# Expert weights of a mixture-of-experts stage loaded in another order of the contraction dimension

### What is the reference?

```python
def hier_moe(h, w_rg, b_rg, w_re, b_re, w_gate, w_up, w_down):
    b, t, d = h.shape
    xf = h.reshape(b * t, d)
    ...
    y = jnp.zeros((b * t, d), f32)
    for e in range(N_EXPERTS):
        hid = jax.nn.silu(xf @ w_gate[e]) * (xf @ w_up[e])     # w_gate, w_up: (32, 1024, 128)
        y = y + combine[:, e:e + 1] * (hid @ w_down[e]).astype(f32)   # w_down: (32, 128, 1024)
    return y.astype(h.dtype).reshape(b, t, d)
```

### What does the change do?

Both layouts compute the same sums over the 1024 rows of a weight; they differ in which rows form one piece of the contraction. Before, partition p holds rows 8p to 8p+7 of `w_gate[e]` and `w_up[e]`: one run of 4096 bytes in HBM and in SBUF for each partition and matrix. After, partition p holds rows p, 128+p, ..., 896+p: eight runs of 512 bytes for each partition and matrix, which land beside each other in `e_raw` as [gate 128 | up 128] for each piece. With that the moving operand of a hidden matmul is one run of 256 elements where it was two of 128, and the transposes read 128 neighbouring elements of `e_rows` where they read every eighth. The down weights, the sizes, the counts of instructions and the waits stay as they are.

```diff
-            w_gate = a["w_gate_2"][0].rearrange("e (p k) n -> p e k n", k=KC)
-            w_up = a["w_up_2"][0].rearrange("e (p k) n -> p e k n", k=KC)
+            w_gate = a["w_gate_2"][0].rearrange("e (k p) n -> p (e k) n", p=P)
+            w_up = a["w_up_2"][0].rearrange("e (k p) n -> p (e k) n", p=P)
...
                 if kind == HIDDEN:
-                    one = bass.ds(group * PER_GROUP + n, 1)
-                    parts = ((e_raw[m][:].rearrange("p k n -> p (k n)")[:, 0:D], w_gate[:, one, :, :]),
-                             (e_raw[m][:].rearrange("p k n -> p (k n)")[:, D:2 * D], w_up[:, one, :, :]))
+                    rows_of = bass.ds((group * PER_GROUP + n) * KC, KC)
+                    parts = ((e_raw[m][:, :, 0:P], w_gate[:, rows_of, :]), (e_raw[m][:, :, P:UC], w_up[:, rows_of, :]))
...
-                    by_rest = e_rows[:, n % 2, :].rearrange("p (q k) -> p k q", k=KC)
-                    block_of = by_rest[:, k] if kind == ROWS else X[:, k, n * P:(n + 1) * P]
+                    block_of = e_rows[:, n % 2, k * P:(k + 1) * P] if kind == ROWS else X[:, k, n * P:(n + 1) * P]
...
-                by_k = [w[m][:].rearrange("p a b -> p (a b)").rearrange("p (s k n) -> p k s n", s=2, k=KC) for w in (e_wh, e_wl)]
                 for kc in range(KC):
                     mm = triple(ps[:, hidden_bank(g), 0:UC], e_xh[:, tile % 2, kc], e_xl[:, tile % 2, kc],
-                                by_k[0][:, kc], by_k[1][:, kc], kc == 0, kc == KC - 1)
+                                e_wh[m][:, kc], e_wl[m][:, kc], kc == 0, kc == KC - 1)
```

### What does the profiler show before the change?

How to read it: one execution, slowest core, us unless ns; L and a number is a source line. 1 busy time by engine, 2 the same in 40 slices (tenths; PEclk the granted TensorE clock), 3 DMA queues, 4 the chain that set the end, 5 groups by cost and what they waited for, 6 DMA issues and landing times.

```text
span 2874.4 us, 37896 instructions
## 1 busy us (share of the span) xinstructions
PE 2685.4 (93%) x14822; PEld 2206.8 (77%) x14822; DVE 1319.6 (46%) x2352; ACT 1199.6 (42%) x1636; POOL 967.4 (34%) x430
## 2 busy tenths in 40 slices
PE   7998999899998999999989989999979989979996
PEld 5774876688886888888768767888849867759996
DVE  2556606553243232323363174442458252357885
ACT  3555523423234243433434333232363354347774
POOL 3221542344453333233216224444513244430000
PEclk9999999999999999999999999999979999989998
DMA  4111331223334322222124222333213311329996
GB/s 151 59 45 44 118 117 43 75 88 103 94 104 132 88 69 65 74 74 62 42 74 132 73 59 73 103 90 100 77 59 103 110 59 53 126 90 343 368 367 241
DMA packets 327712, 312.55 MB, mean 109 GB/s; under 512 B 16346, under 2 KB 306539, under 8 KB 327188
## 3 DMA queue, kind: packets, MB, share of 16 engines
q1 hardware_dynamic: 325252, 302.46, 32.9%
q0 software_dynamic: 1280, 4.21, 0.4%
q10 hardware_dynamic: 1024, 3.70, 0.3%
HBM read 302.43 MB, written 15.81 MB: 111 GB/s over the span
## 4 chain that ended last, share of the span: by engine, by line
issue 47%; PE 29%; POOL 17%; DMA 3%; DVE 2%; ACT 2%; POOLq 0%; SPq 0%; ACTq 0%; DVEq 0%
POOL wl L663 11%; PE ps L1966 8%; PE ps L1968 8%; PE ps L1967 8%; POOL wl L661 6%; DMA e_raw<-in_w_up 2%; PE ps L1962 1%; DVE e_wl L1771 1%; DMA e_raw<-in_w_down 1%; ACT e_wh L1265 1%; PE ps L2277 1%; PE ps L2355 0%; PE ps L2374 0%; PE ps L2322 0%; PE ps L2345 0%
## 5 line engine op out<-in xcount | busy, mean ns | idle before, releaser
L661 POOL TENSOR_TENSOR wl<-raw,wh 128x1024 fp32r<-128x1024 f32 (+1 forms) x191 | 448.9, 2350 | 1564.4 <-ACT wh L723 1564.4
L1966 PE MATMUL ps<-xh,wh 128*128 128x512 f32 x1680 | 679.6, 405 | 58.0 <-issue 29.5
L1967 PE MATMUL ps<-xh,wl 128*128 128x512 f32 x1680 | 664.5, 396 | 0.0
L1968 PE MATMUL ps<-xl,wh 128*128 128x512 f32 x1680 | 664.1, 395 | 0.0
L723 ACT ACTIVATE wh<-raw 128x2048 fp32r<-128x2048 f32 (+1 forms) x191 | 358.6, 1878 | 591.2 <-PE ps L1968 579.6
L663 POOL TENSOR_TENSOR wl<-raw,wh 128x1024 fp32r<-128x1024 f32 (+1 forms) x191 | 485.3, 2541 | 0.0
L1966 PEld LDWEIGHTS ps<-xh,wh 128*128 128x128 f32 x1680 | 321.6, 191 | 152.5 <-issue 61.1
L1968 PEld LDWEIGHTS ps<-xl,wh 128*128 128x128 f32 x1680 | 321.1, 191 | 69.8
L1967 PEld LDWEIGHTS ps<-xh,wl 128*128 128x128 f32 x1680 | 322.0, 192 | 63.4
L1966 PE MATMUL ps<-ah,wh 128*128 128x512 f32 x608 | 240.3, 395 | 7.0 <-DVE X L1497 3.3
L1967 PE MATMUL ps<-ah,wl 128*128 128x512 f32 x608 | 237.4, 390 | 0.0
(11 more groups left out here) (353 smaller groups left out, 4403.9 us busy)
## 6 DMA issues: line engine op xcount, KB each, us to landing
raw<-in_ffn_w_in SPq DMA_DIRECT2D x88, 512.0 KB, 4.9
raw<-in_dil_w_qkv SPq DMA_DIRECT2D x72, 512.0 KB, 4.6
e_raw<-in_w_gate SPq DMA_DIRECT2D x56, 512.0 KB, 5.0
e_raw<-in_w_up SPq DMA_DIRECT2D x56, 512.0 KB, 6.8
e_raw<-in_w_down SPq DMA_DIRECT2D x56, 512.0 KB, 6.2
raw<-in_w_in SPq DMA_DIRECT2D x42, 512.0 KB, 4.5
raw<-in_xatt_w_kv SPq DMA_DIRECT2D x32, 512.0 KB, 4.2
raw<-in_ffn_w_out SPq DMA_DIRECT2D x32, 512.0 KB, 4.0
```

The source lines that it names most:

```text
L661: pool.tensor_tensor(wl[:, s, 0:4, 0:n], raw[:, s, 0:4, 0:n], wh[:, s, 0:4, 0:n].bitcast(F32), ALU.subtract)
L1966: pe.matmul(dst, stat_h, mov_h, start=first, stop=False)
L1967: pe.matmul(dst, stat_l, mov_h, start=False, stop=False)
L1968: return pe.matmul(dst, stat_h, mov_l, start=False, stop=last)
```

### How fast was the old version?

| what | value |
|---|---|
| time, median of 3 | 2876.2 us (2872.56 to 2878.71) |
| the profiled execution's own time | 2876.2 us |
| its span | 2874.4 us |
| mean granted TensorE clock | 0.965 |
| PE busy | 2685.4 us (93%) |
| DVE busy | 1319.6 us (46%) |
| ACT busy | 1199.6 us (42%) |
| HBM read / written | 302.43 MB / 15.81 MB |

### What was predicted before the run?

The prediction took DMA transfers as the only bound: 37.7 us a tile against 34.3 before, about 22 us over 6.5 tiles, less some slack, +17 us. It forecast 2893 us, range 2881 to 2912.

### Faster or slower?

New time over old: 1.0139, so slower.

The changed kernel takes 2915.6 us (median of 4, 2911.49 to 2918.59) against 2874.9 us for the kernel before (median of 4): ratio 1.0139, 95% interval 1.0121 to 1.0157. It is slower by 41 us; the forecast was 2893.

The account below looks back on a forecast made before the run.

Parts of the forecast that it names:

- the rate of 512-byte runs: Experts' stage, gate and up loads: 350 GB/s, so a hidden unit's 1.05 MB takes 3.0 us where it took 2.58.
- TensorE's tile at 34.4 us: Experts' stage: one unit takes TensorE about 2.87 us, so a tile 34.4, against 37.7 us of DMA after the change.
- the forecast of 17 us: Whole kernel: about 22 us more transfers over 6.5 tiles, less what slack takes back, sum +17 us; slower by over 0.2%: 0.84.
- The slack: Experts' stage: TensorE needs a split unit only 8.6 us after it can begin, so loads may fall 4.4 us behind.
- The 6.5: Experts' stage: tiles that aren't loaded ahead, each 3.4 us longer, about 22 us together.
- the transfers the only bound: Experts' stage: two limits lie on top of each other before; after the change transfers alone bind, 3.4 us longer a tile.
- 55 was expected: Transposes of token rows: reading without a stride may save 55 ns in each of 56 loads, 3 us, but TensorE waits anyway.
- The rival: Experts' stage: a full queue moves 512-byte runs at over 370 GB/s, TensorE stays the bound, 2873 us; within 0.2%: 0.10.

### Why was the prediction wrong?

**The cause.** The change cut the gate and up loads from runs of 4096 bytes to runs of 512, and such runs move at 290 GB/s where the long ones move at about 400. With the gate and up loads put back into runs of 4096 bytes and all else of the change kept, the kernel took 2873.8 us, as before (ratio 0.9999). So the loads alone cost the 41 us. And it is the length of a run: with a contiguous source cut into 512-byte pieces only on the way into SBUF the kernel took 2910.4 us; with runs of 1024 bytes 2882.3; with 2048 bytes 2876.4, in a single execution.

**The step that failed: the rate of 512-byte runs.** The prediction took 350 GB/s for them and 378 for 1024-byte runs, from the peaks of short loads that stood alone earlier in the kernel. In the steady stretches of the changed kernel it is 290 and 348. The peak is the opening of a burst: at the start of the changed stage the rate stood at 336 to 347 for some 1.2 us and then at 290. The rate of the 1024-byte runs could have been read beforehand: the kernel before moved its own down weights at 342 in a full stretch. A hidden unit of 1.05 MB thus takes 3.6 us of the transfers, not 3.0, a down unit 3.0, not 2.8, and a tile 8 x 3.6 + 4 x 3.0 + 2.6 = 43.4 us; 43.7 was measured between the down loads of successive tiles.

**A second error hid part of the first.** The prediction set TensorE's tile at 34.4 us, 12 units of 2.87. It left out the transposes: 8 of hidden values, 8 of token rows and up to 8 of the residual for each tile. With them a tile has up to 312 matmuls, and at 422 in 50 us that is 37.0 us; the kernel before took 37.2 for a tile. Against this bound the predicted rates would have given only 37.7 - 37.2 = 0.5 us a tile, about 3 us in all, and nothing once the slack is taken off. So the forecast of 17 us had its sign by luck, from a bound that was too low. With both terms as measured, (43.7 - 37.2) x 6.5 = 42 us, which is the growth of the stage, 253.5 to 295.5 us.

**The slack.** Some 4.4 us was to be hidden, since a split unit is ready ahead of its use. At the start it was so: in the first 30 us of the stage TensorE did 241 matmuls in both kernels while the splits fell back by nearly 5 us. In the total it can't be found, for 6.5 tiles at the full difference already give the whole growth. The 6.5 is the prediction's own count, so how much of the slack was left in the end stays open.

**What held.** Shorter runs did make the transfers the only bound, where before the two limits lay near each other. They weren't level, as the prediction had it. With 404 GB/s for the long runs and 348 for the down units' the transfers of a tile took some 35.4 us before (an estimate from these rates), under TensorE's 37.2. The loads of the transposes' blocks fell by 44 ns, from 195 to 151 ns on the mean, where 55 was expected, and bought nothing: with the weights' loads put back and TensorE the bound again, it still did 423 matmuls in 50 us.

**The rival.** The strongest case for no change was that a full queue moves 512-byte runs at over 370 GB/s, faster than a short burst does. It is the other way round: full, they go at 290.

**What a run costs.** For one of sixteen engines 512 bytes at 291 GB/s are 28.2 ns and 1024 bytes at 348 are 47.1 ns. That is 37 ps a byte and 9 ns a run. From these two alone 2048 bytes should go at 385 GB/s and 4096 at 408; 385 was measured for the one. For the other the kernel with the loads put back moved 404 on the mean of 2695:2704. 37 ps a byte on 16 engines is 432 GB/s, and the Trainium skill (DMA: Bandwidth & Descriptors, Where 436 GB/s comes from) puts the ceiling of the ports at 435.2 GB/s, with which the line through these rates agrees. The same page (Why small descriptors are slow) gives 3 cycles of overhead beside one cycle for each 32 bytes, and 32 bytes of descriptor for each operation; an estimate from both, 20 cycles against 16, would put 512-byte runs at 0.80 of the ceiling, 348 GB/s, and the measured 290 is far below. Its table of specifications lets 512 bytes reach line rate; here they reach 72% of what 4096-byte runs do. Whether the 9 ns sit in the engines or in the feeding of them wasn't settled by time: with the up loads on a second queue the kernel took 2958 to 2970 us, because ScalarE, which issued them, stood waiting for VectorE's split before each issue; in the faster version 4.83 us went by from one rounding to the next. But where both queues stayed full, with half of the packets each, they moved 293 GB/s together. So it isn't one queue that is short; whether the price lies in the engines or in what feeds them for both queues stays open. The Trainium skill (Trainium Kernel Development and Optimization, Key Constraints) says that the queues share the same sixteen engines and that issuing from several saves only the sequencer's issue time; these stretches agree with it.

### What carries over to other kernels?

Take the rate of a load from a stretch in which the queue stays full and has the same run length; a burst of a microsecond or two flatters it, here 350 GB/s against 290. Where one engine and the transfers are nearly even, count every instruction of the period on both sides and compare the sums with a period read from the trace, since the difference of two near sums is the whole forecast. Here a layout that kept one partition's weights in runs of 2048 bytes or more cost nothing that showed (2048 in a single execution), and one of 512 bytes for the sake of contiguous operands bought 2.5 us of cheaper weight loads that were off the path for 41 us of transfers.

### What was not expected of the hardware?

A 512-byte run costs as if 9 ns were added to each, 28 ns in place of 19, and shows this only after 1 to 1.5 us of a burst, at about 350 GB/s before and 290 after. A second queue changes neither figure. And the DMA share read higher when the rate was lower, 1.10 to 1.14 at 315 GB/s against 1.03 at 370: the share says that packets are open, not that bytes move well. Why a burst opens faster than it goes on, no run here shows.
